# A key and value compression that turns its gathered rows on VectorE and multiplies three fp32r products in 32 phases, with six shared load slots

**Profiler page.** One profiled execution on the slowest core, in us unless ns is written; L12 is line 12 of the kernel. 1 busy time (PEld: TensorE's weight loads), 2 busy tenths in 40 slices (PEclk: granted clock), 3 DMA queues, 4 the chain that ended last, 5 costly groups with the idle time before them and its releaser, 6 DMA issues.

```text
span 3676.1 us, 55686 instructions
## 1 busy us (share of the span) xinstructions
PE 3406.7 (93%) x22760; PEld 2861.2 (78%) x22760; DVE 1150.4 (31%) x2551; ACT 941.5 (26%) x1470; POOL 917.1 (25%) x416
## 2 busy tenths in 40 slices
PE   7999999899999999899899989889988988899997
PEld 7999866899999999899766645455554544699997
DVE  3211424321143212500375433343343343322124
ACT  2112100311123111320254432332332333121112
POOL 3333300434334333442000001101111010143432
PEclk9999999999999999899589989999989998899998
DMA  6232311223223232321300223433433351422321
GB/s 145 70 100 66 94 48 57 72 69 96 70 76 80 63 103 63 73 72 53 122 24 1 92 94 130 166 114 123 151 137 129 122 194 58 103 70 74 92 64 39
DMA packets 349483, 328.48 MB, mean 89 GB/s; under 512 B 47685, under 2 KB 328517, under 8 KB 331552
## 3 DMA queue, kind: packets, MB, share of 16 engines
q1 hardware_dynamic: 313560, 178.48, 17.5%
q0 software_dynamic: 21872, 142.00, 10.8%
q10 hardware_dynamic: 13920, 6.14, 0.7%
HBM read 320.36 MB, written 14.58 MB: 91 GB/s over the span
## 4 chain that ended last, share of the span: by engine, by line
PE 83%; issue 5%; DVE 4%; DMA 3%; ACT 3%; POOL 1%; ACTq 1%; DVEq 0%; POOLq 0%; SPq 0%; PEldq 0%
PE psum L1527 49%; PE psum L1929 12%; PE psum L1800 4%; PE psum L1855 3%; PE psum L1758 2%; PE psum L1888 2%; PE psum L1993 2%; PE psum L1866 2%; DMA ring<-in_cache_l_slc_kv,idx_cur 2%; DVE x_lo L1098 1%; DMA extra<-in_cache_l_slc_kv,idx_cur 1%; PE psum L2029 1%; PE psum L1521 1%; PE psum L2008 1%; POOL w_sp L585 1%
## 5 line engine op out<-in xcount | busy, mean ns | idle before, releaser
L1527 PE MATMUL psum<-x_hi,w_sp 128*128 128x288 f32 x5888 | 1035.0, 298 | 34.2 <-DVE x_lo L1098 25.2
L585 POOL TENSOR_TENSOR w_sp<-ring,w_sp 128x2048 fp32r<-128x2048 f32 (+2 forms) x162 | 680.3, 4199 | 1276.1 <-ACT w_sp L739 1276.0
L1527 PEld LDWEIGHTS psum<-x_hi,w_sp 128*128 128x128 f32 x5888 | 875.1, 191 | 38.3 <-issue 23.9
L1527 PE MATMUL psum<-x_lo,w_sp 128*128 128x288 f32 x2944 | 633.7, 297 | 0.0
L1527 PE MATMUL psum<-h_hi,w_sp 128*128 128x288 f32 (+1 forms) x2816 | 500.6, 297 | 0.1
L1527 PEld LDWEIGHTS psum<-x_lo,w_sp 128*128 128x128 f32 x2944 | 478.9, 191 | 0.0
L1929 PE MATMUL psum<-x_room 128*128 128x510 f32 x1024 | 445.4, 593 | 10.4 <-ACT x_room L865 10.4
L1527 PEld LDWEIGHTS psum<-h_hi,w_sp 128*128 128x128 f32 (+1 forms) x2816 | 415.7, 188 | 10.7 <-issue 10.3
L739 ACT ACTIVATE w_sp<-ring 128x2048 fp32r<-128x2048 f32 (+1 forms) x162 | 275.6, 1701 | 443.6 <-PE psum L1527 405.0
L1929 PEld LDWEIGHTS psum<-x_room 128*128 128x128 f32 x1024 | 191.9, 190 | 245.1 <-issue 232.9
L1074 DVE TENSOR_TENSOR h_hi<-act_tmp,psum 128x576 f32 (+1 forms) x88 | 66.3, 754 | 849.6 <-ACT act_tmp L773 849.6
(11 more groups left out here) (273 smaller groups left out, 3704.7 us busy)
## 6 DMA issues: line engine op xcount, KB each, us to landing
ring<-in_w_ffn_in SPq DMA_DIRECT2D x168, 512.0 KB
ring<-in_w_ffn_out SPq DMA_DIRECT2D x32, 640.0 KB
ring<-in_w_ffn_out SPq DMA_DIRECT2D x32, 384.0 KB
ring<-in_w_ffn_out SPq DMA_DIRECT2D x32, 320.0 KB
ring<-in_cache_l_win_kv SPq DMA_DIRECT2D x8, 1024.0 KB, 5.8
out<-in_cache_l_win_kv SPq DMA_DIRECT2D x1, 8064.0 KB
ring<-in_w_in_even SPq DMA_DIRECT2D x6, 1024.0 KB
ring<-in_w_in_odd SPq DMA_DIRECT2D x6, 1024.0 KB
```

Source lines behind the costliest of these rows:

```text
L585: pool.tensor_tensor(w_sp[:, u % 2, 1, 0:w], ring[:, slot, 0:w], w_sp[:, u % 2, 0, 0:w].bitcast(F32), ALU.subtract).then_inc(lo_ready, 1)
L1527: last = pe.matmul(out[:, c], lhsT, rhs[:, c * TH:(c + 1) * TH], start=start, stop=stop)
```

**Starting point.**

| | before |
|---|---|
| time, median of 3 | 3687.96 us |
| the profiled execution's own time | 3678.02 us |
| its span | 3676.1 us |
| TensorE busy | 3406.7 us, 93% |
| VectorE busy | 1150.4 us, 31% |
| ScalarE busy | 941.5 us, 26% |
| GpSimd busy | 917.1 us, 25% |
| sample stage, 2070 to 3130 us: TensorE, VectorE, ScalarE busy | 921.09, 371.50, 344.98 us |
| the same stage: granted TensorE clock, DMA | 0.95 of full speed, 132 GB/s |
| a compression, 2205 to 2280 us: TensorE, VectorE busy | 72.82, 21.11 us |
| the attention behind it, 2280 to 2337 us: TensorE, VectorE busy | 41.71, 25.52 us |

**Reference program.**

```python
def compress_blocks(x, pe, w1, b1, w2):
    ...
    xc = jnp.pad(x, ...).reshape(B, nch, CMP_STRIDE, NSA_KV, NSA_HD)      # CMP_STRIDE 16, NSA_KV 4, NSA_HD 64
    pe = pe.reshape(rc, CMP_STRIDE, NSA_HD)                               # rc = 2
    w1 = w1.reshape(rc, CMP_STRIDE, NSA_HD, CMP_HIDDEN)                   # CMP_HIDDEN 128
    nb = nch - rc + 1
    hid = b1
    for r in range(rc):
        hid = hid + jnp.einsum('bcpgd,pdf->bcgf', xc[:, r:r + nb] + pe[r][:, None, :], w1[r])
    return jax.nn.gelu(hid) @ w2
```

**Patch.** The indices of the cache gathers are permuted so that 32 partitions hold 32 chunks of the same quarter of rows. VectorE turns the gathered rows in 32x32 blocks, straight into the layout that the first layer contracts over. A compression is cut into 32 phases: VectorE turns 128x512 elements, ScalarE copies them to fp32r (high part), VectorE subtracts to get the low part, and TensorE makes 12 fp32r matmuls of 256 columns with weights that are split the same way once. The two halves of a window are summed outside PSUM: ScalarE copies one half out, VectorE adds the other, for each of 8 pieces, and ScalarE applies the gelu. Four phases are in flight. All loads of a sample (8 of the cache, the window, 8 chunks) go through six slots in the order of use. Lines are left out of the diff at "...".

```diff
+XP = 8
+XS = 32
+HS = 8
+NSLOT = 6
...
+        w1_hi = sb("w1_hi", [P, 2, 2, 8, HID], F32R, over="x_room")
+        w1_lo = sb("w1_lo", [P, 2, 2, 8, HID], F32R, over="x_room", skip=4096)
+        w1_raw = ring[:, 0:2, :].rearrange("p v (r k f) -> p v r k f", r=2, k=8)
...
+        ch_hi = sb("ch_hi", [P, 4, 8, 64], F32R, over="w_room")
+        ch_lo = sb("ch_lo", [P, 4, 8, 64], F32R, over="w_room", skip=2048)
+        ch_raw = w_["ch_lo"].rearrange("p (u k c) -> p u k c", u=4, k=8)
...
-        cmp_slots = [ring[:, 0, :], extra[:, :]]
-        slc_slots = [ring[:, 1, :], ring[:, 2, :], ring[:, 3, :], extra2[:, :]]
+        extras = sb("extras", [P, 2, RB])
+
+        kst = [extras[:, s, 0:5 * 256].rearrange("p (i n) -> p i n", i=5) for s in range(2)]
+        slots = [ring[:, s, :] for s in range(RING)] + [extras[:, s, :] for s in range(2)]
+        slot_pairs = [ring[:, 0:2, :], ring[:, 2:4, :], extras[:, :, :]]
...
+        def slot_of(load):
+
+            s = load % NSLOT
+            loads = [n for n in range(WIN_LOAD + 9) if n % NSLOT == s and n != WIN_LOAD]
+            return s, 16 * len(loads), 16 * (loads.index(load) + 1)
...
+            for v in range(2):
+                assert (n0 + 8 + v) % RING == v
+                sp.wait_ge(lo_ready, 6 * FB + 8 + v + 1)
+                for r in range(2):
+                    for q in range(4):
+                        sp.dma_start(w1_raw[q * 32:(q + 1) * 32, v, r],
+                                     cmp_w1[v].rearrange("(r q k j) f -> r q j k f", r=2, q=4, k=8)[r, q]).then_inc(w1_in[v], 16)
...
+            pool.wait_ge(w1_high, 2)
+            pool.tensor_tensor(w1_lo[:, 1], w1_raw[:, 1], w1_hi[:, 1].bitcast(F32), ALU.subtract).then_inc(w1_low[1], 1)
...
+            def gather(load, rows, at):
+
+                s = load % NSLOT
+                pool.indirect_dma_start(out=slots[s], out_offset=None, in_=rows,
+                                        in_offset=bass.IndirectOffsetOnAxis(ap=at, axis=0)).then_inc(slot_full[s], 16)
+
+            def slot_read(b, load):
+
+
+                if load >= 6 and load < 14:
+                    pool.wait_ge(ch_turned, XP + b * XS + 8 * ((load - 6) // 2 + 1))
+                elif load >= 14:
+                    pool.wait_ge(o_ready, NU + b * SU + (1 if load == 14 else load - 10))
+                elif b > 0:
+                    pool.wait_ge(o_ready, NU + (b - 1) * SU + (load + 8 if load < 5 else 7))
+                elif load == 0:
+                    pool.wait_ge(hb_ready, 1)
+                    pool.wait_ge(w1_high, 2)
+                    pool.wait_ge(w1_low[0], 1)
+                    pool.wait_ge(w1_low[1], 1)
+                elif load == 2:
+                    pool.wait_ge(blk_done, blk_pos["odd"] + 11)
+                elif load == 4:
+                    for c in range(2):
...
+            for b in range(DB):
+                for load in range(8):
+                    slot_read(b, load)
+                    gather(load, cmp_rows, idxc[:, b * 8 + load:b * 8 + load + 1])
                 for c in range(1, 9):
-                    if c == 5 and not last:
-                        for i in range(2):
-                            cmp_gather(b, 1, i)
-                    pool.wait_ge(slc_free, b * 9 + (c if c < 4 else c + 1))
-                    apart(pool)
-                    gather(slc_slots[c % 4], slc_rows, (c - 1) % 4, (c - 1) // 4, slc_full[c % 4])
-                if not last:
-                    for s in range(2):
-                        pool.wait_ge(cmp_full[s], b * 64 + 80)
-                    for s in range(4):
-                        pool.wait_ge(slc_full[s], b * 32 + 32)
-            pool.tensor_copy(idx_cur[:, :, 0:2], idx[:, :, 0:2]).then_inc(idx_first, 1)
-            pool.wait_ge(idx_first, 1)
-            for i in range(2):
-                cmp_gather(0, 0, i)
-            for s in range(2):
-                pool.wait_ge(cmp_full[s], 16)
-            with pool.Fori(0, DB - 1) as b:
-                sample(b, False)
-            sample(DB - 1, True)
+                    slot_read(b, WIN_LOAD + c)
+                    gather(WIN_LOAD + c, slc_rows, idx[:, (c - 1) % 4, 2 * b + (c - 1) // 4:2 * b + (c - 1) // 4 + 1])
...
+            def high_phase(i, u, n):
+
+                act.wait_ge(ch_turned, i + 1)
+                act.activation(ch_hi[:, u, :, 0:n], ch_raw[:, u, :, 0:n], ACT.Copy).then_inc(ch_high, 1)
+
+            def first_half(done, v, dst, n):
+
+                act.wait_ge(ch_used, done)
+                act.activation(dst, bank(2 + v, KV * n).rearrange("p (g n) -> p g n", g=KV), ACT.Copy).then_inc(hid_a, 1)
+
+            def gelu(done, v, h):
+
+                act.wait_ge(hid_b, done)
+                act.activation(h, h, ACT.Gelu_apprx_tanh, bias=a_["hb"][:, v:v + 1]).then_inc(gel_ready, 1)
...
+                i0, h0 = o * XS + XP, o * HS + 2
+
+                def at(x, n, step):
+                    return b * step + (x + n)
+
+                def half_of(k):
+                    first_half(at(i0, 4 * k + 4, XS), k % 2, hid[:, k % 2, :, 64 * (k // 2) + 1:64 * (k // 2) + 65], 64)
+
+                def gelu_of(k):
+                    c0 = 64 * (k // 2)
+                    gelu(at(h0, k + 1, HS), k % 2, hid[:, k % 2, :, max(c0, 1):c0 + 64])
+                for i in range(XS):
+                    high_phase(at(i0, i, XS), i % 4, 64)
+                    if i == 4 and o == 1:
                         weights(b)
-                act.wait_ge(hid_step, b * 8 + (o * 8 + 16))
-                for v in range(2):
-                    for gp in range(2):
-                        act.activation(gel[:, v, 2 * gp:2 * gp + 2, 0:NB],
-                                       bank(2 + 2 * v + gp, 2 * NB).rearrange("p (g n) -> p g n", g=2),
-                                       ACT.Gelu_apprx_tanh, bias=a_["hb"][:, v:v + 1]).then_inc(gel_ready, 1)
+                    if i >= 7 and i % 4 == 3:
+                        half_of(i // 4 - 1)
+                    if i >= 9 and i % 4 == 1:
+                        gelu_of((i - 9) // 4)
+                gelu_of(6)
+                half_of(7)
+                gelu_of(7)
...
+            def low_phase(i, u, n):
+
+                dve.wait_ge(ch_high, i + 1)
+                dve.tensor_tensor(ch_lo[:, u, :, 0:n], ch_raw[:, u, :, 0:n], ch_hi[:, u, :, 0:n].bitcast(F32), ALU.subtract)\
+                    .then_inc(ch_low, 1)
+
+            def second_half(done, v, h, n, c0=0):
+
+                dve.wait_ge(hid_a, done)
+                dve.tensor_tensor(h, h, bank(2 + v)[:, 256:256 + KV * n].rearrange("p (g n) -> p g n", g=KV)[:, :, c0:], ALU.add)\
+                    .then_inc(hid_b, 1)
...
+                if i >= 4:
+                    dve.wait_ge(ch_used, i - 3)
+                c0 = (i % 4) * ROW + (i // 4) * 256
+                dve.transpose(ch_raw[:, i % 4, :, 0:32], ptile[:, c0:c0 + 256].rearrange("p (k c) -> p k c", c=32))\
+                    .then_inc(ch_turned, 1)
...
+            def turn(b, o, i):
+
+                G, v, pl = i // 8, i // 4 % 2, i % 4
+                if i % 8 == 0:
+                    for load in (2 * G, 2 * G + 1):
+                        s, each, n = slot_of(load)
+                        dve.wait_ge(slot_full[s], b * each + (o * each + n))
+                dve.wait_ge(ch_used, b * XS + (o * XS + XP + i - 3))
+                apart(dve)
+                c0 = pl * ROW + v * 256
+                dve.transpose(ch_raw[:, pl].rearrange("p k (t c) -> p t k c", t=2),
+                              slot_pairs[G % 3][:, :, c0:c0 + 256].rearrange("p t (k c) -> p t k c", c=32)).then_inc(ch_turned, 1)
...
+                def half_of(k):
+                    c0 = 64 * (k // 2)
+                    second_half(b * HS + (o * HS + 2 + k + 1), k % 2, hid[:, k % 2, :, max(c0, 1):c0 + 64], 64, 0 if c0 else 1)
+                for i in range(XS + 1):
+                    if 4 <= i < XS:
+                        turn(b, o, i)
+                    if i > 0:
+                        low_phase(b * XS + (o * XS + XP + i - 1), (i - 1) % 4, 64)
+                    if i == 4 and o == 1:
+                        merge_weights(b)
+                    if i == 6 and o == 1:
+                        merge(b)
+                    if i == 12 and o == 1:
                         output_rows(b)
-                    for kt in range(2):
-                        for v in range(2):
-                            xtc_round(b * SR + (o * SR + R0 + 4 * (2 * q + kt) + 2 * v + 1), kt, v, 1, P, bk=1 + 6 * v)
-                    if q == 0 and o == 1:
-                        merge(b)
+                    if i >= 8 and i % 4 == 0:
+                        half_of(i // 4 - 2)
+                half_of(7)
...
+                    if a == 10 and not last:
+                        for i in range(4):
+                            turn(b, 1, i)
...
+            def hidden_phase(v, pl, n):
+
+
+                for dh in range(2):
```

(147 more changed lines are left out.)

192 lines of the change are left out of this document (52 added, 140 removed).

**Effect.** The edit saved 5.4% of the run time.

The changed kernel takes 3488.39 us (median of 4 runs, 3478.26 to 3489.78) against 3684.15 us for the kernel before on the same chip: a ratio of 0.9463, 95% interval 0.9440 to 0.9485. That is 5.4%, or 198 us of 3684.15; the medians are 196 us apart.

What follows compares the result with a forecast made beforehand. TensorE was taken to bound the kernel where the change acts, VectorE the changed compression. Compressions 136 us, chunk waits 45 us and prompt 10 us made about 190 us off 3688: 3495 us, range 3430 to 3570.

Steps and rivals of the forecast that it cites:

- Fp32r matmuls of 256 columns at 122 ns: First layer of a compression: a phase of 12 fp32r matmuls takes 1.47 us on TensorE, 32 phases 47 us.
- VectorE, not TensorE, sets a compression, at about 55 us: Compression: turns and subtractions take 44 us on VectorE, additions and merge come on top, so VectorE sets the pace.
- the merge: VectorE's work on the sample before, its reduction alone 1.47 us: about 7 us added to VectorE's load in a compression.
- The waits for chunks of selected rows, 45 us: Sample stage: with six slots the chunks arrive ahead, so waits of 5.6 us a sample go, 45 us in all.
- A compression 17 us shorter, 136 us in all: Sample stage: a compression falls from 73 to about 56 us, 8 x 17 = 136 us.
- The prompt, 10 us: The prompt's compression and its weight load may give 10 us more.
- the projection's row: Profile row of a projection with the same matmul shape: 120 in 14.67 us, the source of 122 ns each.
- a turn at a quarter of the rate: VectorE's 32x32 turn takes 2.3 us, a compression about 105 us, the kernel about 3890 us; chance of slower 0.04.

**Why the prediction held, and where its reasons did not.**

The forecast was 3495 us (range 3430 to 3570), the measured time 3488.39 us.

**The main cause.** The gain comes from taking the 128x128 transposes of the cached rows, and the waits for their copies out of PSUM, off TensorE, by turning the rows on VectorE. With plain fp32 products and late chunk loads, so with hardly more than the turn and early loads of the cached rows, the kernel still took 0.9636 of the time before: 0.0364 of 3684 us, 134 of the 198 us. In its trace the sample stage is 135.3 us shorter than before (925.4 against 1060.7 us). That is about what the transposes of cached rows and the waits for their copies took in the kernel before, 2070 to 3130 us. The first line is the transposes (busy us, mean ns, then idle time before them), the second TensorE's wait for a copy out of PSUM (total us, times, longest us):

```profile
L1800 PE MATMUL psum<-cst,w_room 128*128 128x128 f32 x1024 | 121.9, 279 | 3.9 <-PE psum L2029 3.6 <-ACT big L865 0.3
```

```profile
PE psum L1929 <- ACT x_room L865: 10.4, 32, 0.4
```

Earlier loads of the cached rows cannot explain it: in that stretch no engine of the kernel before shows a wait for a gather of cached rows. A compression with the turn and plain fp32 products took 56.4 us between its first and last product, all of it matmuls at a granted clock of 0.98; before it took 67.2 us and 4 to 5 us of first transposes ahead of it, and the matmuls alone were 4 x 13.92 = 55.7 us of that. The early loads of the selected rows are second: held back alone, they cost 38 us. The three fp32r products are last: with plain fp32 in their place the kernel lost 0.0031, 11 us, within the intervals of the two kernels.

**Fp32r matmuls of 256 columns at 122 ns: right.** A steady phase of twelve takes 1.44 us.

**VectorE, not TensorE, sets a compression, at about 55 us: wrong.** The size was near the measured 51.9 us, the reason was not. The prediction added the durations of VectorE's rows, 0.692 us each, but in a row a turn and a subtraction start only 0.63 and 0.57 us apart, and with the addition VectorE needs 1.28 us a phase, less than TensorE's 1.44 us. Leaving out the third product (low weights times high rows) shortened a compression from 51.9 to 45.7 us; leaving out seven eighths of VectorE's subtraction changed nothing of the 1.44 us and gave 1.8 us. The steady part is TensorE's. What stretches 32 x 1.44 = 46.1 us to 52.9 us in the compression from 2294.5 to 2347.3 us is its start, and here the merge does count, as a stall and not as throughput. Four phases are in flight, and VectorE works some 4 us without a break on the merge of the sample before:

```profile
2304.10 0.96 DVE L1537 TENSOR_TENSOR stat<-w_room,act_tmp 128x768 f32<-128x768 f32 x1
2305.09 1.44 DVE L1538 TENSOR_REDUCE act_tmp<-stat 128x64 f32<-128x768 f32 x1
2306.57 0.20 DVE L1539 COPY act_tmp<-act_tmp 128x64 f32<-128x64 f32 x1
2306.69 0.71 DVE L1394 STREAM_TRANSPOSE w_room<-ring 128x512 f32<-128x512 f32 x1
2307.33 0.65 DVE L1263 TENSOR_TENSOR ch_lo<-w_room,ch_hi 128x512 fp32r<-128x512 f32 x1
```

This is VectorE of the changed kernel in time order. The subtraction at 2307.33 us is the one that TensorE waits for (2.67 us here). The rest is the clock: TensorE's matmuls start 0.21 us apart from 2294.5 to 2299.1 us and again from 2309.4 to 2312.7 us, 0.12 us apart elsewhere. Some 37 matmuls at 0.09 us more make 3.4 us. Stall and clock together give 6.1 of the 6.8 us. The first sample's compression, which has no merge of a sample before it, took 48.1 us; the other seven took 52.1 to 52.9 us.

**The waits for chunks of selected rows, 45 us: right.** They were 48.7 us in all samples and left TensorE's list of waits; with the loads held back 45.0 us came back.

**A compression 17 us shorter, 136 us in all: a little low.** First products of one sample to first products of the next fell from 131.5 to 107.0 us, 24.5 us where 17 and 5.6 had been forecast; the sample stage lost 201.5 us instead of 181.

**The prompt, 10 us: wrong.** It gave 1.6 us. Its 96 fp32r matmuls have 128 columns only and took 20.7 us at a granted clock of 0.50, 0.21 us apart. With plain fp32 products the same 8 phases took 9.8 us, in part because there are only 64 records, which were also 0.21 us apart at 0.50, and in part because the granted clock rose to 1.00 on the way. The forecast's 10 us rested on no row; the projection's row, of 256 columns, did not cover this shape.

**Left out: the cost of the new index table.** ScalarE starts 16 small loads for it at the beginning, 22.1 us for 15 of them, and copies no weights meanwhile. The changed kernel reached the statistics behind the first feed-forward layer 15.9 us later than the kernel before; with these loads moved to GpSimd and a later stage it was 8.5 us earlier again. This loss and the 8.4 us missing in the prompt took back the 20.5 us that the sample stage gained beyond the forecast, so the sum came out closer than its terms. That it came within 7 us is luck.

**The other side, a turn at a quarter of the rate: no.** The turn of 512 elements a partition took 703 ns, a copy of that size from PSUM 691 ns. The forecast's working of this case had a slip: a quarter of the rate of 0.692 us is 2.8 us a turn, not 2.3. By the page "Vector Engine (DVE) Microarchitecture Reference" of the Trainium skill, section 3.8 "The reshape front-end and per-opcode configuration", the 32x32 transpose is pipelined to sustain one element per cycle per lane. The trace agrees in so far as the turn took hardly longer than that copy, 703 ns beside 691 ns; no row here counts cycles.

**What to carry to other kernels.**

Where TensorE is the busy engine, look first at the work on it that is only rearrangement: moving transposes to an engine with a third of its time in use paid 134 us here, while the change of number format, with its extra copies and subtractions on the other engines, paid 11 us, no more than the scatter. Before saying which engine sets the pace of a pipeline, take the distance between starts in a row, not the sum of durations, and ask separately for stalls: a burst on a side engine longer than the buffers in flight costs time even where that engine has slack. Loads of a few bytes started by an engine that feeds TensorE cost their issue time there, even when nobody waits for the data.

**What the runs showed of the hardware.**

**Narrow fp32r products.** At the lower of the two clock levels (0.50 granted, 1.2 GHz), fp32r matmuls of 128 columns start as far apart as those of 256. The first two lines are a sample's compression, the last two the prompt's, in TensorE's time order of the changed kernel.

```profile
2295.70 0.41 PE L1856 MATMUL psum<-ch_hi,w_lo 128*128 128x256 f32 x1
2295.91 0.41 PE L1854 MATMUL psum<-ch_hi,w_hi 128*128 128x256 f32 x1
```

```profile
1779.92 0.41 PE L1856 MATMUL psum<-ch_hi,w_lo 128*128 128x128 f32 x1
1780.13 0.41 PE L1854 MATMUL psum<-ch_hi,w_hi 128*128 128x128 f32 x1
```

Both pairs are 0.21 us apart, so at this level halving the columns saved nothing. No run here has fp32r matmuls of 128 columns at the full clock.

**The granted clock.** The lower level held for 4.5 us at the start of a compression, behind an attention in which TensorE was busy 39.51 of 48.00 us and, at its end, waited 1.42 and 0.69 us for ScalarE and 1.61 us for VectorE, and for 3.1 us once more shortly behind the stall of 2.67 us. In the plain fp32 variant, without that stall, two whole compressions show 0.98.

**Starts of loads.** ScalarE took 22.14 us to start 15 loads of 8 partitions by 256 bytes, about 1.5 us each. GpSimd, to which they were moved in one variant, took 11.93 us for 15 of the same loads, about 0.8 us each.
